# The seven-product FFN in layers 1 to 3 of a four-layer diffusion step, with the modulation cut into half units

## The diff under test

The seven-product FFN now serves layers 1, 2 and 3. The order of the seven products and of their operands is another: accumulation goes through PSUM in a corner bank that ScalarE copies out in between (`corner_copied`), and VectorE has three corner steps a set in place of five. In layers 1 and 2 the modulation is formed in 48 half units of two slices each (`half_step`: four passes over 128x512), loaded by ScalarE's queue into two buffers. Each down panel of the first two groups takes two of them, 13 of the 20 sets take one, and the last group's first two panels take two and one. The weight stream is renumbered, as a layer with sets streams only four plain chunks. The diff is cut to its core.

```diff
-LAST_LAYER = DEPTH - 1
-SEVEN_FROM = LAYER_BASE[LAST_LAYER] + C_MIX[MIXER[LAST_LAYER]]
...
+SEVEN_LAYERS = (1, 2, 3)
+PLAIN = 4
...
+RAW_PRODUCTS = (0, 1, 5)
+SUM_BANK = {2: 1, 3: 0, 4: 2, 6: 3}
+SUM_READ = {2: 4, 3: 3, 4: 2, 6: 4}
+SUM_ORDER = (2, 3, 4, 6)
 QUARTER = 4 * P
...
+def operand_order():
+
+
+    order = []
+    for g in range(GROUPS):
+        sets = range(GROUP_SETS[g], GROUP_SETS[g + 1])
+        order.append((sets[0], 0))
+        for s in sets:
+            order += [(s, 1), (s, 2), (s, 3), (s, 4)]
+            if s + 1 in sets:
+                order.append((s + 1, 0))
+            order += [(s, 5), (s, 6)]
+        order += [(("down", g, c), h) for c in range(KD) for h in range(2)]
+    return order
...
+HALVES = 48
+SET_HALVES = {_s: 1 for _s in range(1, SETS) if _s % 3}
+DOWN_HALVES = {**{(_g, _c): 2 for _g in range(GROUPS - 1) for _c in range(KD)}, (GROUPS - 1, 0): 2, (GROUPS - 1, 1): 1}
...
+                def seven_set(s, g):
+
+                    opening, more = s == GROUP_SETS[g], s + 1 < GROUP_SETS[g + 1]
+                    if opening:
+                        if s == 0:
+                            pe.wait_ge(q.sil, q.at.sil + 2)
+                        else:
+                            pe.wait_ge(q.upd, q.at.upd + KD * g - 1)
+                        product(s, 0, corner(s), *plain(0, 0), True)
+                    else:
+                        pe.wait_ge(s7.post, at.post + 3 * s - 2)
                     if s == 0:
-                        pe.wait_ge(q.sil, q.at.sil + 2)
-                    elif opening:
-                        pe.wait_ge(q.upd, q.at.upd + KD * g - 1)
-                    elif s % 2:
-                        pe.wait_ge(s7.silu, at.silu + 3 * (s // 2) + 1)
-                    else:
-                        pe.wait_ge(s7.act, at.act + 3 * (s // 2 - 1) + 1)
-                    product(o, 4, *plain(0, 0), True)
-                    pe.wait_ge(s7.dlo, at.dlo + 4 * s + 1)
-                    if s == 0:
-                        pe.wait_ge(s7.tsum, at.tsum + 5)
-                    elif not opening:
-                        pe.wait_ge(s7.post, post - 4)
-                    product(o + 1, 5, *mixed(0), True)
-                    pe.wait_ge(s7.dlo, at.dlo + 4 * s + 2)
-                    if s == 0:
-                        pe.wait_ge(s7.tlo, at.tlo + 1)
                         pe.wait_ge(q.act, q.at.act + 2)
                     elif opening:
                         pe.wait_ge(q.upd, q.at.upd + KD * g)
-                    else:
-                        pe.wait_ge(s7.post, post - 1)
-                    product(o + 2, 6, *mixed(1), True)
-                    pe.wait_ge(s7.dlo, at.dlo + 4 * s + 3)
+                    product(s, 1, 5, *plain(1, 0), True)
+                    if s == 0:
+                        pe.wait_ge(s7.tsum, at.tsum + 5)
+                    pe.wait_ge(s7.copied, at.copied + 3 * s + 1)
+                    product(s, 2, corner(s), *mixed(0), False)
                     if s == 0:
                         pe.wait_ge(s7.tlo, at.tlo + 2)
...
+                def load_half(n):
+
+                    if n >= HALVES or not ahead:
+                        return
+                    if n >= 2:
+                        act.wait_ge(unit_used, USED_BASE[1] + HALVES * (L - 1) + n - 1)
+                    l, c = unit_source(L, n // 2)
+                    k = 2 * (n % 4)
+                    src = a["ada_w"][l].rearrange("(k p) n -> p k n", p=P)
+                    act.dma_start(m_seven_ada.half[n % 2][:, :, :], src[:, k:k + 2, c * 512:(c + 1) * 512]).then_inc(unit_land[n % 2], 16)
...
+                def corner_copied(s, j):
+
+
+                    gated, o = s % 2 == 0, OPERAND_AT[s, j]
+                    if not gated and j == 0:
+                        act.wait_ge(q.lo, q.at.lo + 2 + s // 2 * 2)
+                    elif s == 0:
+                        act.wait_ge(q.act, q.at.act + (2 if j else 1))
+                    elif gated:
+                        act.wait_ge(s7.act, at.act + 4 * (s // 2 - 1) + (4 if j else 1))
+                    act.wait_ge(s7.prod, at.prod + o + 1)
+                    nc.scalar.copy((m.G if gated else m.U)[:, {0: 0, 2: 1, 4: 3}[j], :], ps[:, 4 if gated else 7, 0:HT]).then_inc(s7.copied, 1)
...
+                def half_step(n):
+
+                    if not ahead:
+                        return
+                    c, kh = divmod(n, 4)
+                    used = USED_BASE[1] + HALVES * (L - 1)
+                    dve.wait_ge(unit_land[n % 2], 16 * (2 + UNIT_BASE[1] // 2 + HALVES // 2 * (L - 1) + n // 2 + 1))
+                    acc, part = m.acc, m_seven_ada.part[c // 6]
+                    for k in range(2):
+                        for cd in range(2):
+                            by, unit = sc_c[:, 2 * kh + k, cd:cd + 1], m_seven_ada.half[n % 2][:, k, :]
+                            if kh == 0 and k == 0:
+                                last = ts(acc[:, cd, :], unit, by, None, ALU.mult)
+                            else:
+                                last = stt(acc[:, cd, :], unit, by, acc[:, cd, :], ALU.mult, ALU.add)
+                        if k == 0:
+                            ch(last)
+                    last.then_inc(unit_used, 1)
+                    dve.wait_ge(unit_used, used + n + 1)
+                    if kh == 3:
+                        flat = acc.rearrange("p d n -> p (d n)").rearrange("p (b x) -> p b x", x=32)
+                        nc.vector.tensor_reduce(part[:, 32 * (c % 6):32 * (c % 6) + 32], flat, AX.X, ALU.add, apply_transpose=True).then_inc(unit_red, 1)
+                        dve.wait_ge(unit_red, RED_BASE[L] + c + 1)
 
                 first_act(0)
...
                 dn = 0
                 for g in range(GROUPS):
                     for s in range(GROUP_SETS[g], GROUP_SETS[g + 1]):
-                        o, opening, gated_set, more = set_operand(s), s == GROUP_SETS[g], s % 2 == 0, s + 1 < GROUP_SETS[g + 1]
-                        post = at.post + 5 * s
-                        c12, c21, c22 = (m.G, m.U)[s % 2][:, 1, :], (m.G, m.U)[s % 2][:, 2, :], (m.G, m.U)[s % 2][:, 3, :]
-
-                        def corner(out, bank, u):
-
-                            if gated_set:
-                                last = tt(out, u, ps[:, bank, 0:HT], ALU.add)
-                            else:
-                                last = stt(out, ps[:, bank, 0:HT], -1.0, u, ALU.mult, ALU.subtract)
-                            last.then_inc(s7.post, 1)
-
+                        opening, gated_set, more = s == GROUP_SETS[g], s % 2 == 0, s + 1 < GROUP_SETS[g + 1]
+                        post, acts, silus = at.post + 3 * s, at.act + 4 * (s // 2), at.silu + 3 * (s // 2)
+                        D, G, U = m.G if gated_set else m.U, m.G, m.U
+                        done = lambda j: dve.wait_ge(s7.prod, at.prod + OPERAND_AT[s, j] + 1)
                         if more:
                             weight_sums(s + 1)
                         if gated_set and not opening:
-                            act_low(2 + s - 2)
-                            act_low(3 + s - 2)
-                        dve.wait_ge(s7.first, at.first + s + 1)
-                        dve.wait_ge(s7.prod, at.prod + o + 2)
-                        tt(m.u2[:, :], m.p1[:, :], ps[:, 5, 0:HT], ALU.subtract).then_inc(s7.post, 1)
-                        dve.wait_ge(s7.post, post + 1)
-                        dve.wait_ge(s7.prod, at.prod + o + 3)
-                        tt(m.u3[:, :], m.u2[:, :], ps[:, 6, 0:HT], ALU.add).then_inc(s7.post, 1)
+                            pair_low(s // 2 - 1)
+                        dve.wait_ge(s7.copied, at.copied + 3 * s + 1)
+                        done(1)
+                        tt(D[:, 0, :], D[:, 0, :], ps[:, 5, 0:HT], ALU.add).then_inc(s7.post, 1)
+                        if not gated_set:
+                            dve.wait_ge(s7.post, post + 1)
+                            dve.wait_ge(s7.silu, silus + 3)
+                            tt(U[:, 0, :], U[:, 0, :], G[:, 0, :], ALU.mult).then_inc(s7.act, 1)
                         if more:
-                            sum_low(s + 1, 1)
                             sum_low(s + 1, 2)
-                        dve.wait_ge(s7.post, post + 2)
-                        dve.wait_ge(s7.prod, at.prod + o + 4)
-                        corner(c22, 7, m.u3[:, :])
+                            sum_low(s + 1, 3)
+                        for n in HALVES_OF[s]:
+                            half_step(n)
+                        dve.wait_ge(s7.copied, at.copied + 3 * s + 3)
+                        tt(D[:, 3, :], D[:, 3, :], ps[:, 6, 0:HT], ALU.add).then_inc(s7.post, 1)
+                        if not gated_set:
+                            dve.wait_ge(s7.post, post + 2)
+                            stt(U[:, 3, :], U[:, 3, :], -1.0, G[:, 3, :], ALU.mult, ALU.mult).then_inc(s7.act, 1)
                         if more:
-                            sum_low(s + 1, 3)
```

(145 more changed lines are left out.)

401 lines of the change are left out of this document (226 added, 175 removed).

## The program it belongs to

```python
def adaln(cond, w, b):
    m = (jax.nn.silu(cond) @ w + b)[..., None, :]
    return jnp.split(m, 6, axis=-1)

def modulate(x, shift, scale):
    return x * (1.0 + scale) + shift

def swiglu(h, wg, wu, wd):
    return (jax.nn.silu(h @ wg) * (h @ wu)) @ wd

    for layer in range(DEPTH):
        mp = adaln(c_ctx, ada_w[layer], ada_b[layer])
        ms = adaln(c, ada_w[layer], ada_b[layer])
        ...
        fp = swiglu(modulate(yp, mp[3], mp[4]), ffn_wg[layer], ffn_wu[layer], ffn_wd[layer])
        fs = swiglu(modulate(ys, ms[3], ms[4]), ffn_wg[layer], ffn_wu[layer], ffn_wd[layer])
        yp = layer_norm(ALPHA * yp + mp[5] * fp, ln_g[layer, 1], ln_b[layer, 1])
        ys = layer_norm(ALPHA * ys + ms[5] * fs, ln_g[layer, 1], ln_b[layer, 1])
```

## The kernel as it stood

| | us | share |
|---|---|---|
| median of three runs | 3642.81 | |
| profiled execution, its own time | 3643.86 | |
| its span | 3642.1 | 100% |
| TensorE (PE) busy | 3347.9 | 92% |
| VectorE (DVE) busy | 2463.9 | 68% |
| GpSimd (POOL) busy | 1819.6 | 50% |
| ScalarE (ACT) busy | 1046.3 | 29% |
| chain that ended last: PE / DVE | | 75% / 15% |

### Profiler output for the unedited kernel

The page is one execution under the profiler, slowest core; times in us unless marked ns, Lnnn a source line. Parts: engine busy times, 40 slices in busy tenths (PEclk is TensorE's granted clock), DMA queues, the critical chain, the costliest instruction groups (busy, mean ns, idle before and its releaser), DMA issues.

```text
span 3642.1 us, 72747 instructions
## 1 busy us (share of the span) xinstructions
PE 3347.9 (92%) x30644; PEld 3155.3 (87%) x30644; DVE 2463.9 (68%) x3554; ACT 1046.3 (29%) x2118; POOL 1819.6 (50%) x1441
## 2 busy tenths in 40 slices
PE   7888999999789778889999996999999999999997
PEld 5667899999789678888999995899998777899997
DVE  6666788787872567745875769885667565674556
ACT  4333231011353345542310013310013333252432
POOL 4585456565255655625565552565564222443322
PEclk9999999999899899999999997999999999999998
DMA  7111134443255444332343431344332000222221
GB/s 250 58 53 36 59 128 162 145 141 109 76 178 174 127 99 100 84 100 64 122 156 122 134 110 44 108 153 133 121 119 78 24 18 18 64 71 81 93 67 55
DMA packets 230318, 367.59 MB, mean 101 GB/s; under 512 B 105648, under 2 KB 113008, under 8 KB 229872
## 3 DMA queue, kind: packets, MB, share of 16 engines
q1 hardware_dynamic: 172752, 250.82, 22.9%
q10 hardware_dynamic: 57248, 112.18, 9.0%
HBM read 326.41 MB, written 36.54 MB: 100 GB/s over the span
## 4 chain that ended last, share of the span: by engine, by line
PE 75%; DVE 15%; ACT 3%; issue 3%; DMA 2%; SPq 1%; ACTq 0%; POOL 0%; DVEq 0%; POOLq 0%
PE ps L1184 47%; PE ps L1397 7%; PE ps L1468 4%; PE ps L1606 3%; PE ps L1253 2%; PE ps L1619 2%; PE ps L1637 2%; DVE x L2984 1%; PE ps L1578 1%; DVE m_mx L3292 1%; DVE ps L3537 1%; DVE x L2971 1%; DVE s_T L3536 1%; PE ps L1737 1%; DVE ln_cols L2944 1%
## 5 line engine op out<-in xcount | busy, mean ns | idle before, releaser
L943 POOL TENSOR_SCALAR w_hi<-w_raw 128x1024 fp32r<-128x1024 f32 x292 | 340.6, 1166 | 921.8 <-PE ps L1184 658.1
L2868 DVE SCALAR_TENSOR_TENSOR f_acc<-f_unit,silu_c,f_acc 128x512 f32<-128x512 f32 x532 | 614.4, 1195 | 8.2
L948 POOL TENSOR_TENSOR w_lo<-w_raw,w_hi 128x512 fp32r<-128x512 f32 x292 | 462.5, 1584 | 0.0
L1184 PE MATMUL ps<-f_hhi,w_hi 128*128 128x320 f32 x1968 | 448.5, 309 | 0.0
L1184 PE MATMUL ps<-f_hlo,w_hi 128*128 128x320 f32 x1968 | 448.4, 309 | 0.0
L1184 PE MATMUL ps<-f_hhi,w_lo 128*128 128x320 f32 x1968 | 448.2, 309 | 0.0
L946 POOL TENSOR_TENSOR w_lo<-w_raw,w_hi 128x512 fp32r<-128x512 f32 x292 | 425.3, 1456 | 24.4
L1184 PEld LDWEIGHTS ps<-f_hhi,w_lo 128*128 128x128 f32 x1968 | 329.2, 188 | 0.0
L1184 PEld LDWEIGHTS ps<-f_hhi,w_hi 128*128 128x128 f32 x1968 | 329.1, 188 | 0.0
L1184 PEld LDWEIGHTS ps<-f_hlo,w_hi 128*128 128x128 f32 x1968 | 328.9, 188 | 0.0
L2895 DVE SCALAR_TENSOR_TENSOR x<-ps,mod,x 128x320 f32<-128x320 f32 (+2 forms) x288 | 108.6, 433 | 282.7 <-PE ps L1184 186.4
(11 more groups left out here) (504 smaller groups left out, 8241.6 us busy)
## 6 DMA issues: line engine op xcount, KB each, us to landing
w_raw<-in_w SPq DMA_DIRECT2D x312, 512.0 KB, 3.5
f_unit<-in_ada_w ACTq DMA_DIRECT2D x76, 1024.0 KB, 5.7
up_scratch<-r_o ACTq DMA_DIRECT2D x40, 320.0 KB, 2.5
ada_ring<-in_ada_w SPq DMA_DIRECT2D x8, 1024.0 KB, 6.6
late_step<-in_ada_w SPq DMA_DIRECT2D x32, 256.0 KB, 3.5
w_raw<-in_w SPq DMA_DIRECT2D x24, 256.0 KB, 3.0
s_LW<-up_scratch SPq DMA_DIRECT2D x16, 320.0 KB, 5.5
s_LA<-up_scratch SPq DMA_DIRECT2D x8, 640.0 KB, 7.3
```

The lines of the kernel that those rows point to most:

```text
L943: nc.gpsimd.tensor_scalar(whi[:, slot, :], raw[:, raw_slot, :], 1.0, 0.0, ALU.mult, ALU.add).then_inc(w_hi_done, 1)
L948: nc.gpsimd.tensor_tensor(wlo[:, slot, half:], raw[:, raw_slot, half:], whi[:, slot, half:].bitcast(F32), ALU.subtract).then_inc(w_split, 1)
L1184: last = mm(ps[:, 2 * b + h, 0:HT], w, r[:, h * HT:(h + 1) * HT], start=kt == 0 and n < 2, stop=kt == KT - 1 and n >= 4)
L2868: last = stt(acc[:, cd, :], unit[:, k, :], by, acc[:, cd, :], ALU.mult, ALU.add)
```

## Forecast, written ahead of the run

TensorE was taken to bound the plain FFN, with VectorE's modulation passes costing most in the downs. Per layer 29 us saved, 48 lost less some overlap: 15 slower, 30 for two layers, giving 3672 us, range 3602 to 3722.

## Timing with the edit

Run time went up by 3.9%.

The changed kernel takes 3787.19 us (median of four runs, 3781.55 to 3790.04), beside 3645.82 us for the kernel before on the same chip. The ratio is 1.0386, with a 95% interval of 1.0365 to 1.0407. The profiled execution has a span of 3787.6 us against 3642.1.

What follows compares the result with a forecast made beforehand.

Steps and rivals of the forecast that it cites:

- the saving of the seven products: Layers 1 and 2: 12 of 96 matmuls fewer in each of 20 sets, 35 us a layer, perhaps 29 after the longer opening.
- three corner steps in place of five: Sets of layers 1 and 2: VectorE's own work falls by some 30 us, partly because two of five corner steps go.
- The modulation in the down panels: First two groups' downs: eight panels go from 56.30 to about 80 us, 24 more per group, 48 a layer.
- the reading that GpSimd sets the price of a pass: VectorE modulation passes, layers 1 and 2: two SBUF operands suffer while GpSimd runs, so 0.95 us a pass, 3.8 a half unit.
- The modulation among the sets: Sets of layers 1 and 2: about 12.7 us with a half unit against 12.3; the neighbour without one recovers most.
- overlap into the sets: Layers 1 and 2: some of the downs' 48 us loss overlaps into the sets, leaving each layer 15 us slower.
- The strongest way to the other side: Layers 1 and 2: passes near 0.75 us, lag absorbed by sets, downs near 65 us, kernel about 3615 us; faster given 0.31.

## Looking back

### Why the prediction was wrong

It forecast slower, and the time did get slower, but by 141 us where 30 were forecast: 3672 us, with 3602 to 3722 as the range, against 3787.19. The main cause of the measured outcome is VectorE's modulation passes standing behind GpSimd's weight subtractions. Left out, the passes take the kernel to 3670.38 us, so they cost 117 us; with the subtractions cut to 8 columns the same passes cost 41 (3685.37 against 3644.78). So 76 of the 141 us come only from the two together. The prediction had this cause in its sum, at 88 us for the passes. The step that failed is the other one, the saving of the seven products.

- **Saving of the seven products: 29 us a layer forecast, none seen. This is the step that failed.** The seven products form a tile from seven block products instead of eight, a set of them for each of 20 tiles of an FFN. The forecast took the old form of layer 3 as the model, counted TensorE's missing matmuls as time saved, and counted three corner steps in place of five as a gain for VectorE. In the old form layer 3's FFN took 455.70 us against 481.00 for a plain one, a saving of 25. But the change also reordered the products, so that they accumulate in a corner bank of PSUM that ScalarE has to copy out between them. With the new form in layer 3 alone its FFN took 476.50 us and the kernel 3667.23, so 20.8 of the 25 us were gone there. With the new form in all three layers and the passes left out, layer 1's FFN took 481.80 us, no less than the plain one: TensorE was busy for 26.5 us less, as the missing products let one expect, but idle for 31 us in place of 4, 16 of them in waits for these copies. That kernel took 25 us more than the one before, where the forecast's saving alone puts it 58 below: 83 of the 111 us that are missing, of which 21 are layer 3's, which the sum left out. The forecast priced VectorE's steps and not the new link through ScalarE, which lay in the diff: 8.6 us of layer 3's loss came back when ScalarE copied that corner before two casts of the pair instead of after them.
- **The modulation in the down panels (the FFN's second product, eight panels behind each group of sets): 48 us a layer forecast, 44 measured.** With only the passes among the sets kept, the kernel took 3699.71 us, 87.5 less than 3787.2. Eight panels took 76.50 us in place of 56.30, with VectorE busy in 74.55; about 80 were forecast. This step held, and with it the reading that GpSimd sets the price of a pass. The price was luck in part: 0.95 us was forecast for every pass and 0.958 measured in the mean, but that mean is made of 0.90 in these panels and 1.00 to 1.16 among layer 1's sets.
- **The modulation among the sets: a half unit (four passes) was said to be mostly recovered by the neighbour set without one.** With the passes among the sets alone the kernel took 29.3 us more than with none, 15 a layer. A set's sums, low parts, corner steps and half unit go in one order on VectorE, and a corner step that TensorE needs stands behind the half unit: in layer 1 TensorE waited 8.6 us for such steps of gate sets, and with the passes left out it shows no such wait. In all, the passes cost 58 us a layer where the forecast had 44 (48 less 4 of overlap into the sets). This is the rest, 29 us for two layers.
- **The strongest way to the other side** put passes near 0.75 us at 3615 us. That price was seen: with small subtractions a pass took 0.748 us and eight panels 58.00, better than the 65 supposed, and the kernel still took 3685.37 us. The saving fell short here too: with small subtractions and without the passes layer 1's FFN took 467.90 us, 13 less than the plain one where 29 were forecast, layer 3's loss stayed, and the kernel took 3644.78 us, level with the 3646 of before. The passes put 41 us on top of that.

TensorE's own time grew too. In layer 1's FFN it was busy for 467.55 us at a mean granted clock of 0.95, and without the passes for 450.74 at 0.99: of the 59 us that the passes cost a layer, 17 are longer matmuls and 42 idle time.

### What to carry to other kernels

When work moves to an engine with idle time, price it by what runs beside it there. In the eight sets of layer 1's second group VectorE is busy for 76% and GpSimd for 33% of the time, and still one stands in the other's way: a blocked pass took up to 1.8 us instead of 0.75. When a change also reorders a stage that it was not about, price that stage in its old place first: layer 3, which the change only rearranged, lost 20.8 us. Look at what stands ahead of a copy that hands a PSUM bank back: moved ahead of two casts on ScalarE, such a copy gave 8.6 us back in this layer.

### What the runs showed of the hardware

A VectorE pass over 128x512 with both inputs in SBUF took 748 ns in the median and up to 1805 beside GpSimd's subtractions, and no more than 767 when these were cut to 8 columns. The mean went from 958 ns to 748, 0.21 us for each of 336 passes, or 71 us. The kernel fell by 102, but 26 of these also go when the passes are left out. The 76 that come only from passes and subtractions together are near the 71 by which the passes grew longer.

In one stretch TensorE's granted clock fell to the lower of its two levels and rose again. These are windows of the kernel after, around the start of layer 1's second group, where TensorE waited for the last down update:

```profile
1935.00:1940.00 5.00, 4.46 (x32) 4.20 (x30) 4.93 (x8) 1.24 (x2) 1.49 (x2) 1.00 0.41 111
1940.00:1945.00 5.00, 1.98 (x12) 1.71 (x12) 4.93 (x8) 0.59 (x1) 1.23 (x1) 0.90 0.67 204
1945.00:1950.00 5.00, 0.70 (x3) 0.71 (x4) 4.76 (x9) 0.94 (x2) 1.27 (x1) 0.50 0.68 208
1950.00:1955.00 5.00, 5.00 (x23) 5.00 (x23) 3.75 (x6) 0.59 (x1) 0.00 (x0) 0.58 0.19 50
1955.00:1960.00 5.00, 5.00 (x36) 5.00 (x36) 1.33 (x3) 2.45 (x5) 0.08 (x1) 1.00 0.15 59
```

TensorE was idle for most of 1940 to 1950. The granted clock (1.00 is 2.4 GHz, 0.50 is 1.2 GHz) stood at 0.50 in 1945 to 1950 and at 0.58 in the mean of the next 5 us, in which 23 matmuls are recorded instead of 36. Ahead of it, in 1925 to 1930, TensorE was busy for 3.77 of 5 us, and the clock was 1.00.
